# Product-key scores by way of transposed queries instead of a product of the two weights, with another order of the opening loads

## The chip, the cores and the metric

The kernel runs on one core of one Trainium2 chip. The metric is the device time of one execution in microseconds; the time of a kernel is the median of its runs. Everything is computed in float32.

## What is computed

One layer is computed for 1024 prompt tokens and 64 sample tokens: three attention branches (a gated linear one, a forgetting one, a cross-attention into 256 memory tokens) share one input projection, are gated and projected out, and then each token goes through a mixer of 16,384 single-neuron experts, of which it uses 8 x 16.

```
h = rmsnorm(x, g_attn)
gq, gk, gv, gg, ga, fq, fk, fv, ff, mq, gates = split_cols(h @ w_in)
...
proj = einsum('nbtc,ncd->nbtd', stack([o_gla, o_fox, o_mem]), w_branch)
x = x + einsum('btnd,nbtd->btd', sigmoid(gates), proj) @ w_out
x = x + peer_ffn(rmsnorm(x, g_ffn), w_q, sub_keys, u_tab, v_tab)

def peer_ffn(xb):                                      # 8 heads, 128 keys a side, top 16
    q = (xb @ w_q).reshape(blk, 8, 2, 128)
    s = einsum('thpc,hpkc->thpk', q, sub_keys)         # the scores
    s1, i1 = top_k(s[:, :, 0], 16); s2, i2 = top_k(s[:, :, 1], 16)
    top, pos = top_k((s1[..., :, None] + s2[..., None, :]).reshape(blk, 8, 256), 16)
    idx = take_along_axis(i1 * 128 + i2, pos); g = softmax(top)
    a = gelu(einsum('thkd,td->thk', u_tab[idx], xb))
    return einsum('thk,thkd->td', g * a, v_tab[idx])
```

w_q is 1024 x 2048 and sub_keys is 16 x 128 x 128 (8 heads, two sides each). For a head and side, the score is h times w_q's 128 columns times the transposed sub-keys: the two last factors can be multiplied ahead, or the first two first.

## The kernel before, in words

**Units.** The 1088 tokens are nine tiles (eight of 128, one of 64) in four groups: [0], [1, 2], [3, 4, 5], [6, 7, 8]. A group has a *front*, all the work up to its scores, in steps: `in_prep` (norm, h transposed and stored to `hT_sp`), `in_unit` (8 blocks of w_in times each tile), `mix` and `fox` (the branches of a tile, "the mixer" here), `past`, `gate` (8 blocks of gate and branch weights, three steps each), `out` (w_out in two halves, residual, second norm, h transposed again to `hT_out`), and `sco`.

**Scores.** The opening multiplies the two weights of the scores: `pre` steps 6 to 21 load 128 columns of w_q (transposed, `load_wq`), multiply them with the sub-keys of that head and side (eight matmuls of 128x128 on PE, L1165), copy the product (ScalarE for even ones L1388, VectorE for odd ones L1774) and store it to `rw_sp` (SP, L807). A `sco` step (g, k, j) then multiplies `hT_out` of tile j with the k-th quarter of this product: eight matmuls of 512 columns into one of four banks (PA, PB), L1131; `rw_sp` comes through the same two weight buffers as all other weights (`load_item`, an item ahead of its use). The scores are copied and stored to `sc_sp`, from where `load_sc` fetches a head's 256 for the pick.

**Pairs.** Behind the front stand 544 `pair` steps, two experts of every token of a tile each: POOL gathers the 128 rows of an expert's u and v (128x2048 float32) by an indirect DMA into one of eight ring slots (L1815); VectorE takes the dot with u (L1700); ScalarE makes the weight (L1344, L1347, L1355); PE adds up the v rows with a diagonal matrix (L1181), or VectorE does (L1716) for the rows that `rows_apart` puts there: both rows of a pair beside which a long step (`in_unit`, `gate`, `out`, `sco`) stands, else one, none in the last group. The next head's pick (top 16 of each side, of the sums, softmax) stands in four pieces beside a head's pairs.

**Order.** `make_plan` writes the order out: first the front of group 0 with the `pre` steps set in, then `start` (loads of scores, h and residual; the pick of head 0; the first gathers), then the pairs of group g, the front of group g+1 spread beside them by the weights in `front_steps`. The last group's 160 pairs have no front beside them. SP, PE and POOL go through the plan with `walk`; ScalarE and VectorE with `trail`, which does a long step of a pair only behind the expert work of the next pair. Each engine's instructions run in this order, so one that waits holds what stands behind it. All DMAs but the gathers are issued by SP, in one order.

**Places that the change touches on SP.** `in_prep(0, 0)` loads the tokens, a gain and the first two blocks of w_in (`open_run`), and `pre(0)` behind it the memory tokens, their weights w_kv (in pieces of 2 KB) and nine small constants, all on the semaphore `s_pre`, on whose 160 (all ten loads) ScalarE and VectorE wait in `pre(0)`. `gate` at (k, b) = (0, 0) waits for the branches' outputs, loads the second gate block and then the transposed h. w_out is read in pieces of 2 KB, a gate block in rows of 18 KB.

Of the kernel before, what the change touches and what calls it, by code (L numbers as in the profile page):

```python
# [11 lines left out]
D = 1024  # L12
# [36 lines left out]
PRE_MEM, PRE_STEPS = 6, 6 + 2 * HEADS + 1  # L49
# [81 lines left out]
def front_steps(g):  # L131
# [11 lines left out]
    steps += [(("sco", g, k, j), 7.0) for k in range(4) for j in range(n)]  # L143
# [3 lines left out]
def make_plan():  # L147
# [28 lines left out]
def rows_apart():  # L176
# [108 lines left out]
def layer(nc, c, t_in, outs, dram, ctx):  # L285
# [68 lines left out]
    sco = [flat(A0 + 7680 + k * 512, 512) for k in range(3)]  # L354
    gf_bc = flat(A0 + 10752, 1024)
# [29 lines left out]
    def rcube(at, a, b):  # L385
# [17 lines left out]
    proj, hT_sp, x1, h_sp, sc_sp, rw_sp, kT_sp, mkT_sp = dram  # L403
# [70 lines left out]
    def item_used(item):  # L474
# [8 lines left out]
        return s_cmm, 4 * t0 + (k + 1) * n  # L483
# [8 lines left out]
    def trail(front, experts):  # L492
# [3 lines left out]
        for expert, beside in PLAN:  # L496
# [5 lines left out]
            for step in beside:  # L502
                if step[0] in ("in_unit", "gate", "sco") and expert and expert[0] == "pair":
# [20 lines left out]
    def _(sp):  # L524
        def load_item(k):
# [37 lines left out]

        def in_prep(g, p):
            t0, n = first_of(g), len(GROUPS[g])
            if p == 0:
# [5 lines left out]
                sp.dma_start(g_bc[:, :], t_in["g_attn"][0:1, :].broadcast_to([128, D])).then_inc(s_gin, 16)  # L572
# [1338 lines left out]
```

## Time and profile before

| | |
|---|---|
| median of three runs | 4313.7 us (4313.29 to 4313.73) |
| span of the profiled execution | 4314.6 us |
| that execution's own time | 4314.6 us (the span is taken as its time) |
| PE busy | 3156.9 us (73%) |
| VectorE busy | 3013.9 us (70%) |
| ScalarE busy | 1514.2 us (35%) |
| POOL busy | 1223.6 us (28%) |
| bytes moved | 1471.50 MB, 341 GB/s over the span |
| of them gathers (software queue) | 1140.92 MB, 66.5% of the engines' time |

Busy shares are means over stages of different limits, so the table by stretches is to be read first: per window it gives busy time and count of each engine, the clock granted to TensorE as a share of 2.4 GHz, the busy share of the 16 DMA engines and their rate. A row of the timeline gives start and length in us, the engine, the line, what is written from what, how often, and in brackets how long the engine was idle before and what ended that. A float32 matmul of the program shows as two records, so x16 are eight products. SPq is the issuing of DMAs on SyncE. A name such as c_area is a piece of on-chip memory that many buffers share.

### The profile page before, as it was taken

The numbers are of one execution on the slowest core, as the hardware profiler recorded it, in microseconds if no ns is written. First come the engines' busy times: TensorE is split into PE (matmuls) and PEld (weight loads), VectorE is DVE, ScalarE is ACT, GpSimd is POOL, SyncE is SP. The second block draws the span as 40 slices with busy tenths as digits, with TensorE's granted clock in tenths as the row PEclk, the third lists the DMA queues.
The fourth block names the chain that finished last, engine by engine and source line by source line (L and its number), as shares of the span: only waits on it lengthen the run. The fifth ranks groups of instructions, "written<-read, shape, count | busy, mean of one in ns | idle before, by whom it ended". The sixth has DMA issues, their size and how long they took to land. (4 is left out here: it accounts for less than half of the span.)

```text
span 4314.6 us, 32736 instructions
## 1 busy us (share of the span) xinstructions
PE 3156.9 (73%) x9555; PEld 1655.2 (38%) x9555; DVE 3013.9 (70%) x6215; ACT 1514.2 (35%) x3513; POOL 1223.6 (28%) x1122
## 2 busy tenths in 40 slices
PE   5785866985967769977676767658867667777767
PEld 2572345831434445532232444325532222222222
DVE  0213665767877769868897887768868977667687
ACT  1211154423136645422322654434432233333333
POOL 0001111223321222323343222242323444444433
PEclk9897967986977789988798777669978899999999
DMA  4767856989986788989999888788979999999998
GB/s 166 268 222 288 355 191 229 378 335 392 410 319 226 277 313 353 388 321 419 372 412 378 301 305 322 271 334 354 401 303 408 401 414 421 421 415 412 408 372 370
DMA packets 277896, 1471.50 MB, mean 341 GB/s; under 512 B 40581, under 2 KB 91781, under 8 KB 127125
## 3 DMA queue, kind: packets, MB, share of 16 engines
q0 software_dynamic: 156672, 1140.92, 66.5%
q1 hardware_dynamic: 121044, 328.49, 20.4%
q8 instruction: 76, 1.25, 0.1%
q14 instruction: 104, 0.84, 0.1%
HBM read 1408.90 MB, written 60.40 MB: 341 GB/s over the span
## 5 line engine op out<-in xcount | busy, mean ns | idle before, releaser
L1815 POOL DMA_INDIRECT c_ring<-in_uv,l_idx x1088 | 1216.7, 1118 | 3067.6 <-DVE l_ysb L1716 1858.0
L1181 PE MATMUL c_p_y<-c_ring,l_diag 128*128 128x512 f32 (+1 forms) x2152 | 1234.0, 717 | 546.1 <-ACT l_diag L1355 537.5
L1700 DVE CUSTOM_DVE_ANT_0 c_ring<-c_ring,l_h_cur 128x1024 f32<-128x1024 f32 x1088 | 1302.4, 1220 | 353.9 <-DMA c_ring<-in_uv,l_idx 346.0
L1181 PEld LDWEIGHTS c_p_y<-c_ring,l_diag 128*128 128x128 f32 (+1 forms) x2152 | 432.3, 216 | 1207.2 <-ACT l_diag L1355 757.9
L1344 ACT ACTIVATE l_gel<-l_dots 128x2 f32<-128x2 f32 x544 | 110.7, 203 | 1730.7 <-DVE l_dots L1700 1729.4
L1716 DVE SCALAR_TENSOR_TENSOR l_ysb<-c_ring,l_wgt,l_ysb 128x1024 f32<-128x1024 f32 x550 | 705.0, 1282 | 15.1
L1344 ACT ACT_TABLE_LOAD x207 | 265.6, 1283 | 61.2 <-DVE l_dots L1700 57.8
L1347 ACT ACTIVATE l_wgt<-l_gel,l_gw 128x1 f32<-128x1 f32 x1088 | 261.3, 287 | 18.0
L874 PE MATMUL c_PB<-c_area 128*128 128x451 f32 (+1 forms) x576 | 227.0, 549 | 0.9 <-DMA c_area<-in_w_in 0.9
L874 PE MATMUL c_PC<-c_area 128*128 128x451 f32 (+1 forms) x576 | 223.1, 542 | 1.7 <-DMA c_area<-in_w_in 1.7
L1086 PE MATMUL c_PA<-c_area 128*128 128x128 f32 (+3 forms) x512 | 133.2, 417 | 86.4 <-DMA c_area<-hT_sp 58.0
L1355 ACT ACTIVATE l_diag<-c_ident,l_wgt 128x128 f32<-128x128 f32 x474 | 176.4, 397 | 11.3
L874 PEld LDWEIGHTS c_PB<-c_area 128*128 128x128 f32 (+1 forms) x576 | 106.9, 187 | 120.6 <-issue 117.6
L874 PEld LDWEIGHTS c_PC<-c_area 128*128 128x128 f32 (+1 forms) x576 | 105.1, 184 | 118.2 <-issue 114.5
L1086 PEld LDWEIGHTS c_PA<-c_area 128*128 128x128 f32 x512 | 94.4, 205 | 125.5 <-issue 93.9
L1131 PE MATMUL c_PA<-c_area 128*128 128x512 f32 (+1 forms) x288 | 134.0, 625 | 7.0 <-ACT c_area L1310 6.9
L1026 PE MATMUL c_PC<-c_ident,c_area 128*128 128x128 f32 (+2 forms) x328 | 65.6, 315 | 89.1 <-ACT c_area L1288 45.7
L1131 PE MATMUL c_PB<-c_area 128*128 128x512 f32 (+1 forms) x288 | 127.0, 597 | 2.4 <-DMA c_area<-rw_sp 2.4
L1086 PE MATMUL c_PC<-c_area 128*128 128x128 f32 (+3 forms) x512 | 124.9, 398 | 0.0
L1086 PE MATMUL c_PB<-c_area 128*128 128x128 f32 (+3 forms) x512 | 124.6, 397 | 0.0
L1114 PE MATMUL c_PA<-c_area 128*128 128x512 f32 (+1 forms) x192 | 93.5, 645 | 33.1 <-DMA c_area<-in_w_out 23.2
L1086 PEld LDWEIGHTS c_PC<-c_area 128*128 128x128 f32 x512 | 89.6, 194 | 34.8 <-issue 5.3
(275 smaller groups left out, 3628.4 us busy)
## 6 DMA issues: line engine op xcount, KB each, us to landing
c_area<-in_w_gb SPq DMA_DIRECT2D x32, 2304.0 KB, 11.7
c_area<-in_w_in SPq DMA_DIRECT2D x32, 1804.0 KB, 11.4
c_area<-rw_sp SPq DMA_DIRECT2D x16, 2048.0 KB, 11.9
c_ring<-in_uv,l_idx POOLq DMA_INDIRECT x1088, 10.4
c_area<-in_w_out SPq DMA_DIRECT2D x8, 2048.0 KB, 16.2
proj<-c_area SPq DMA_DIRECT2D x64, 225.5 KB, 7.6
c_area<-proj SPq DMA_DIRECT2D x8, 1288.0 KB, 5.7
c_area<-in_x_all SPq DMA_DIRECT2D x16, 512.0 KB, 17.2
```

The source lines that it names most:

```text
L874: ins = mm_(banks[2 + u % 4][:T, :PW], hT_in[:, dt, j * 128:j * 128 + T], w[:, dt * PW:(dt + 1) * PW], start=dt == 0, stop=dt == DT - 1)
L1026: ins = tr_(PC[:widths[b], (b % 4) * 128:(b % 4) * 128 + T], prob[h % 2][:T, b * 128:b * 128 + widths[b]], c.ident[:T, :T])
L1086: mm_(ps[:, 0:N], w[:, at:at + 128], g_hT[:, e, 0:N], start=e == 0, stop=e == DT - 1)
L1114: ins = mm_((PA, PB)[j % 2][:T, half * 512:(half + 1) * 512], mixT[:, dt, j * 128:j * 128 + T], w[:, dt * 512:(dt + 1) * 512], start=dt == ...
L1131: ins = mm_(banks[v % 4][:T, :], hT_out[:, dt, j * 128:j * 128 + T], w[:, dt * 512:(dt + 1) * 512], start=dt == 0, stop=dt == DT - 1)
L1181: ins = mm_(p_y[:T, e * 512:(e + 1) * 512], diag[:, j, :T], ring[:, j, D + e * 512:D + (e + 1) * 512], start=r == 0 and q == 0 and k == 0, ...
L1344: a_(gel[:, c0:c0 + PAIR], dots[:, c0:c0 + PAIR], ACT.Gelu).then_inc(s_ae, 1)
L1347: ins = nc.scalar.mul(wgt[:, c0 + k:c0 + k + 1], gel[:, c0 + k:c0 + k + 1], gw[:, head % 3, c0 + k:c0 + k + 1])
L1355: ins = nc.scalar.mul(diag[:, (n * PAIR + k) % RING, :T], unit[:, :T], wgt[:, c0 + k:c0 + k + 1])
L1700: ins = nc.vector.tensor_tensor_reduce(out=ring[:, j, 0:D], in0=ring[:, j, 0:D], in1=h_cur[i % 2][:, :], scale=1.0, scalar=0.0, op0=ALU.mu ...
L1716: nc.vector.scalar_tensor_tensor(out=y[:T, :], in0=ring[:T, j, D:2 * D], scalar=wgt[:T, col:col + 1], in1=y[:T, :], op0=ALU.mult, op1=ALU. ...
L1815: nc.gpsimd.indirect_dma_start(out=ring[:, j, :], out_offset=None, in_=t_in["uv"][:, :], in_offset=bass.IndirectOffsetOnAxis(ap=idx[:, hea ...
```

## The change

The product of weights goes: the 16 `pre` steps with their loads, copies and stores, and `rw_sp`. Instead each group computes transposed queries. Sixteen `q` steps of a group multiply 128 columns of w_q (eight 128x128 pieces, held still) with `hT_out` of all tokens of the group into bank 4 or 5 (the halves of PC, one for even and one for odd steps), and ScalarE or VectorE copies the result into one of two buffers of four. Behind each four `q` steps (one step later in the plan) stand the `sco` steps: four matmuls of 128x128 per tile. The sub-keys, 1 MB in pieces of 512 bytes, are loaded for each group into the place of x and hn, once these are stored; w_q comes through the weight buffers where `rw_sp` did, as many bytes.

Besides: the eight `pre` steps left stand one plan entry later. The opening loads go out in another order, and the small constants have a semaphore of their own. w_kv and w_out lie in memory by rows of 16 KB. The transposed h is loaded ahead of the second gate block. What `start` did is split: the loads stand behind the last `q` step of group 0 (the first of them waiting for the first store of scores alone), and `early` (pick of head 0, first gathers) stands at the last `sco` of group 0. A pair beside a `q` step counts as long, so 562 instead of 550 rows are summed on VectorE.

```diff
@@ front_steps, make_plan, rows_apart
-    steps += [(("sco", g, k, j), 7.0) for k in range(4) for j in range(n)]
+    for k in range(5):
+        if k < 4:
+            steps += [(("q", g, r), 8 * tokens_of(g) / 600.0) for r in range(4 * k, 4 * k + 4)]
+        if k:
+            steps += [(("sco", g, k - 1, j), 1.5) for j in range(n)]
...
-        at = e if e < 8 else e + 2
-        plan[at] = (("pre", e), plan[at][1])
-    plan.append((("start",), []))
+        plan[e + 1] = (("pre", e), plan[e + 1][1])
+    early = [steps[0] for _, steps in plan].index(("sco", 0, 3, 0))
+    plan[early] = (("early",), plan[early][1])
...
-            long = any(step[0] in ("in_unit", "gate", "out", "sco") for step in beside)
+            long = any(step[0] in ("in_unit", "gate", "out", "q", "sco") for step in beside)
@@ SyncE
-                sp.dma_start(w[:, 0:4096], rw_sp[n]).then_inc(s_w[k % 2], 16)
+                sp.dma_start(w[:, 0:4096], t_in["w_q"][n]).then_inc(s_w[k % 2], 16)
             else:
-                sp.dma_start(w[:, 0:4096].rearrange("p (a b) -> p a b", a=DT),
-                             t_in["w_out"][:, n * 512:(n + 1) * 512].rearrange("(a p) n -> p a n", p=128))\
-                    .then_inc(s_w[k % 2], 16)
+                sp.dma_start(w[:, 0:4096], t_in["w_out"][n]).then_inc(s_w[k % 2], 16)
...
+        def open_memory():
+            sp.dma_start(g_bc[:, :], t_in["g_attn"][0:1, :].broadcast_to([128, D])).then_inc(s_gin, 16)
+            sp.dma_start(m_x[:, :, :], t_in["mem"].rearrange("(a p) d -> p a d", p=128)).then_inc(s_pre, 16)
+            sp.dma_start(m_g[:, :], t_in["mem_g_in"][0:1, :].broadcast_to([128, D])).then_inc(s_pre, 16)
+            load_item(0)
+            for n in range(2):
+                sp.dma_start(m_w[n][:, :, :].rearrange("p a n -> p (a n)"), t_in["w_kv"][n]).then_inc(s_pkv, 16)
+            load_item(1)
...
@@ gate(g, 0, 0) on SyncE
+                sp.dma_start(g_hT[:, :, 0:N], hT_sp3[:, :, t0 * 128:t0 * 128 + N]).then_inc(s_hTl, 16)
                 load_item(ITEM["gate", g, 1])
-                sp.dma_start(g_hT[:, :, 0:N], hT_sp3[:, :, t0 * 128:t0 * 128 + N]).then_inc(s_hTl, 16)
@@ out_ and q_ on SyncE
+                if j == n - 1:
+                    for k in range(t - min(n, 2) + 1, t + 1):
+                        sp.wait_ge(s_spill[k % 2], 32 * (k // 2 + 1))
+                    sp.dma_start(skT[:, :, :], t_in["sub_kT"].rearrange("h c k -> c h k")).then_inc(s_sk, 16)
+
+        def q_(g, r):
+            if r % 4 == 3:
+                next_item(("sco", g, r // 4))
+            if g == 0 and r == 15:
+                load_sc(0)
+                load_sc(1)
+                load_h(0)
+                load_x1(0)
...
@@ TensorE
+        def q_(g, r):
+            N, u = tokens_of(g), 16 * g + r
+            if r % 4 == 0:
+                pe.wait_ge(*item_ready(("sco", g, r // 4)))
+            if r == 0:
+                pe.wait_ge(s_hT2, first_of(g) + len(GROUPS[g]))
+            if r >= 2:
+                pe.wait_ge(s_qev[r % 2], 8 * g + r // 2)
+            w = W[ITEM["sco", g, r // 4] % 2]
+            for dt in range(DT):
+                at = dt * 512 + (r % 4) * 128
+                ins = mm_(banks[4 + r % 2][:, 0:N], w[:, at:at + 128], hT_out[:, dt, 0:N],
+                          start=dt == 0, stop=dt == DT - 1)
+            ins.then_inc(s_qmm, 1)
...
-            for dt in range(DT):
-                ins = mm_(banks[v % 4][:T, :], hT_out[:, dt, j * 128:j * 128 + T], w[:, dt * 512:(dt + 1) * 512],
-                          start=dt == 0, stop=dt == DT - 1)
+            for m_ in range(4):
+                ins = mm_(banks[v % 4][:T, m_ * NK:(m_ + 1) * NK], qT_out[k % 2][:, m_, j * 128:j * 128 + T],
+                          skT[:, 4 * k + m_, :], start=True, stop=True)
             ins.then_inc(s_cmm, 1)
@@ ScalarE (VectorE the same for odd r, into bank 5)
+        def q_(g, r):
+            N = tokens_of(g)
+            if r % 2 == 0:
+                act.wait_ge(s_qmm, 16 * g + r + 1)
+                if r >= 8 and r % 4 == 0:
+                    act.wait_ge(s_cmm, 4 * first_of(g) + (r // 4 - 1) * len(GROUPS[g]))
+                nc.scalar.copy(qT_out[r // 4 % 2][:, r % 4, 0:N], banks[4][:, 0:N]).then_inc(s_qev[0], 1)
...
             if e == 0:
-                act.wait_ge(s_pre, 160)
+                act.wait_ge(s_pre, 32)
```

The first place is SyncE at the start of the opening. Before (in_mem is the memory tokens, in_w_kv their weights):

```order
L562 DMA c_area<-in_x_all 128x1024
L572 DMA c_area<-in_g_attn 128x1024
L533 DMA c_area<-in_w_in 128x3608 x2
L778 DMA c_ring<-in_mem 128x2x1024
L780 DMA c_ring<-in_w_kv 128x8x512 x2
L787 DMA c_ring<-in_mem_g_in 128x1024
L787 DMA l_m_gk<-in_mem_g_k 128x128
```

And of the change:

```order
L560 DMA c_area<-in_x_all 128x1024
L563 DMA c_area<-in_g_attn 128x1024
L564 DMA c_ring<-in_mem 128x2x1024
L565 DMA c_ring<-in_mem_g_in 128x1024
L536 DMA c_area<-in_w_in 128x3608
L568 DMA c_ring<-in_w_kv 128x4096 x2
L536 DMA c_area<-in_w_in 128x3608
L574 DMA l_m_gk<-in_mem_g_k 128x128
```

The memory tokens and their gain moved ahead of the first block of w_in, the second block behind the memory weights.

The second place is SyncE at the end of the opening, where sc_sp is the scores in memory and l_sc a head's scores on the chip. Before:

```order
L540 DMA c_area<-rw_sp 128x4096 [waits l_cmm]
L749 DMA sc_sp<-c_area 128x512 [waits l_cev1]
L533 DMA c_area<-in_w_in 128x3608 [waits l_cmm]
L749 DMA sc_sp<-c_area 128x512 [waits l_cev0]
L533 DMA c_area<-in_w_in 128x3608 [waits l_cmm]
L749 DMA sc_sp<-c_area 128x512 [waits l_cev1]
L756 DMA l_sc<-sc_sp 128x256 [waits l_cput2,l_cput1,l_cput0]
L756 DMA l_sc<-sc_sp 128x256
```

And of the change:

```order
L761 DMA c_area<-in_sub_kT 128x16x128 [waits l_spill0]
L540 DMA c_area<-in_w_q 128x4096 [waits l_qmm] x2
L776 DMA sc_sp<-c_area 128x512 [waits l_cev0]
L536 DMA c_area<-in_w_in 128x3608 [waits l_qmm]
L776 DMA sc_sp<-c_area 128x512 [waits l_cev1]
L536 DMA c_area<-in_w_in 128x3608 [waits l_qmm]
L785 DMA l_sc<-sc_sp 128x256 [waits l_cput0]
L785 DMA l_sc<-sc_sp 128x256
L792 DMA l_h_cur<-h_sp 128x1024 [waits l_spill0]
L800 DMA l_ysb<-x 128x1024 [waits l_spill0]
L776 DMA sc_sp<-c_area 128x512 [waits l_cev0]
L776 DMA sc_sp<-c_area 128x512 [waits l_cev1]
```

The loads of scores now stand ahead of the last two stores of scores, but still behind a block of w_in; the load of the sub-keys is new.

The third place is PE at the scores of tile 0. Before:

```order
L1131 MATMUL c_PA<-c_area 128x512 [waits l_hT2,l_x1,l_w0]
L1131 MATMUL c_PA<-c_area 128x512 x7
L1131 MATMUL c_PA<-c_area 128x512 [waits l_w1]
...
L1131 MATMUL c_PB<-c_area 128x512 [waits l_w1]
```

And of the change, around the first score step (l_qev0 and l_qev1 count the copies of queries on ScalarE and VectorE):

```order
L1124 MATMUL c_PC<-c_area 128x128 [waits l_qev0]
L1124 MATMUL c_PC<-c_area 128x128 x7
L1124 MATMUL c_PC<-c_area 128x128 [waits l_qev1]
L1124 MATMUL c_PC<-c_area 128x128 x7
L1141 MATMUL c_PA<-c_area 128x128 [waits l_x1,l_sk,l_qev1,l_qev0]
L1141 MATMUL c_PA<-c_area 128x128 x3
L1124 MATMUL c_PC<-c_area 128x128 [waits l_qev0,l_w0]
```

Each query step waits for the copy of the step two before it; the score step waits for the copies of the queries just made.

## Rows read from the trace of the kernel before

**Rows 1.** Table by stretches (window, length, busy per engine, PEclk, DMA share, GB/s)
```profile
401.00:1049.00 648.00, 492.60 (x1630) 304.50 (x1630) 420.86 (x824) 226.04 (x472) 136.13 (x128) 0.82 0.81 314
1904.00:1992.00 88.00, 82.24 (x187) 36.13 (x188) 75.45 (x130) 18.39 (x53) 27.93 (x26) 0.98 1.00 401
3471.00:4300.00 829.00, 606.12 (x1268) 223.21 (x1268) 589.96 (x1471) 285.21 (x894) 346.57 (x324) 0.97 1.00 410
```

**Rows 2.** Timeline of the opening, ScalarE and PE
```profile
39.80 1.06 ACT L1364 ACTIVATE c_ring<-c_ring 128x1024 f32<-128x1024 f32 x1 [30.75 <-DMA c_gm_bc<-in_mem_g_q]
51.99 7.30 PE L874 MATMUL c_PB<-c_area 128*128 128x451 f32 x16
137.71 6.33 PE L874 MATMUL c_PC<-c_area 128*128 128x451 f32 x16 [1.25 <-DMA c_area<-in_w_in]
154.44 0.38 PE L892 MATMUL c_PC<-c_ident,c_area 128*16 128x128 f32 x1 [5.11 <-DMA l_V<-proj]
```

**Rows 3.** Table by stretches, the opening's loads and first projections
```profile
8.00:24.00 16.00, 0.00 (x0) 0.00 (x0) 0.00 (x0) 1.04 (x1) 0.00 (x0) 1.00 0.94 365
52.00:80.00 28.00, 28.00 (x74) 13.59 (x74) 0.63 (x1) 2.56 (x3) 0.00 (x0) 1.00 0.49 168
```

**Rows 4.** Lines of the opening (0 to 396): busy, mean ns, idle before and releasers
```profile
L1165 PE MATMUL c_p_y<-c_ring 128*128 128x128 f32 x256 | 42.8, 336 | 25.6 <-ACT c_ring L1388 10.3 <-DVE c_ring L1774 9.3 <-DMA c_ring<-in_w_qT 6.0
L1150 PE MATMUL c_p_y<-c_ring 128*128 128x512 f32 x64 | 27.8, 592 | 0.0
L1774 DVE COPY c_ring<-c_p_y 128x1024 f32<-128x1024 f32 x8 | 9.8, 1222 | 26.7 <-PE c_p_y L1165 16.7 <-DMA rw_sp<-c_ring 10.0
L1388 ACT COPY c_ring<-c_p_y 128x1024 f32<-128x1024 f32 x8 | 8.1, 1010 | 40.9 <-PE c_p_y L1165 29.2 <-DMA rw_sp<-c_ring 11.7
```

**Rows 5.** Table by stretches, two stretches of the mixer of tile 0
```profile
175.00:192.00 17.00, 16.09 (x140) 14.27 (x140) 6.99 (x18) 9.22 (x16) 0.00 (x0) 1.00 0.64 204
192.00:212.00 20.00, 7.04 (x40) 6.56 (x39) 4.69 (x10) 3.79 (x9) 0.00 (x0) 0.64 0.79 275
```

**Rows 6.** PE where a gate or w_out starts: timeline, and the page's group
```profile
246.33 3.75 PE L1086 MATMUL c_PA<-c_area 128*128 128x128 f32 x16 [11.09 <-DMA c_area<-hT_sp]
2907.82 6.16 PE L1086 MATMUL c_PA<-c_area 128*128 128x320 f32 x16 [25.84 <-issue]
3178.86 9.74 PE L1114 MATMUL c_PA<-c_area 128*128 128x512 f32 x16 [18.06 <-DMA c_area<-in_w_out]
...
L1086 PE MATMUL c_PA<-c_area 128*128 128x128 f32 (+3 forms) x512 | 133.2, 417 | 86.4 <-DMA c_area<-hT_sp 58.0
```

**Rows 7.** DMA issues: count, KB each, median us from issue to landing
```profile
c_area<-in_w_gb SPq DMA_DIRECT2D x32, 2304.0 KB, 11.7
c_area<-in_w_out SPq DMA_DIRECT2D x8, 2048.0 KB, 16.2
```

**Rows 8.** Timeline of the end of the opening, PE, SP and POOL
```profile
341.73 16.93 PE L1131 MATMUL c_PA<-c_area 128*128 128x512 f32 x32 [1.19 <-ACT c_area L1310]
368.20 7.13 PE L1131 MATMUL c_PB<-c_area 128*128 128x512 f32 x16 [1.27 <-DMA c_area<-rw_sp]
383.38 0.80 SPq L756 DMA_DIRECT2D l_sc<-sc_sp  x2
395.57 1.12 POOL L1815 DMA_INDIRECT c_ring<-in_uv,l_idx  x1 [388.28 <-DVE l_gw L1690]
```

**Rows 9.** Prices: groups of the page, and one PE row of the timeline
```profile
L1131 PE MATMUL c_PA<-c_area 128*128 128x512 f32 (+1 forms) x288 | 134.0, 625 | 7.0 <-ACT c_area L1310 6.9
L1131 PE MATMUL c_PB<-c_area 128*128 128x512 f32 (+1 forms) x288 | 127.0, 597 | 2.4 <-DMA c_area<-rw_sp 2.4
...
830.67 3.62 PE L1086 MATMUL c_PC<-c_area 128*128 128x256 f32 x16
...
L1716 DVE SCALAR_TENSOR_TENSOR l_ysb<-c_ring,l_wgt,l_ysb 128x1024 f32<-128x1024 f32 x550 | 705.0, 1282 | 15.1
L1114 PE MATMUL c_PA<-c_area 128*128 128x512 f32 (+1 forms) x192 | 93.5, 645 | 33.1 <-DMA c_area<-in_w_out 23.2
```

More of the change, by code:

```diff
@@ L354, in layer @@
     sco = [flat(A0 + 7680 + k * 512, 512) for k in range(3)]
+    qT_out = [cube(A0 + 9216 + k * 1536, 4, 384) for k in range(2)]
+    skT = cube(A0, 16, NK)
     gf_bc = flat(A0 + 10752, 1024)
@@ L502, in trail @@
             for step in beside:
-                if step[0] in ("in_unit", "gate", "sco") and expert and expert[0] == "pair":
+                if step[0] in ("in_unit", "gate", "q", "sco") and expert and expert[0] == "pair":
                     left.append(step)
@@ L840, in _ @@
         walk({"in_prep": in_prep, "in_unit": in_unit_, "mix": mix, "fox": fox,
-              "past": past, "gate": gate, "out": out_, "sco": sco_},
-             {"pre": pre, "start": start, "pair": pair, "end": end}, True)
+              "past": past, "gate": gate, "out": out_, "q": q_, "sco": sco_},
+             {"pre": pre, "pair": pair, "end": end}, True)
     @block.tensor
@@ L1158, in pre @@
                 ins.then_inc(s_pp, 1)
-            r = e - PRE_MEM
-            if 0 <= r < 16:
-                if r == 0:
-                    pe.wait_ge(s_psk, 16)
-                pe.wait_ge(s_wq[r % 3], 16 * (r // 3 + 1))
-                for dt in range(DT):
-                    ins = mm_(p_y[:, dt * 128:(dt + 1) * 128], wq[r % 3][:, dt * 128:(dt + 1) * 128], skT[:, r, :],
-                              start=True, stop=True)
-                ins.then_inc(s_pp, 1)
         def pair(i, r, q):
@@ L1186, in _ @@
         walk({"in_prep": in_prep, "in_unit": in_unit_, "mix": mix, "fox": fox,
-              "past": past, "gate": gate, "out": out_, "sco": sco_}, {"pre": pre, "pair": pair}, True)
+              "past": past, "gate": gate, "out": out_, "q": q_, "sco": sco_}, {"pre": pre, "pair": pair}, True)
     @block.scalar
@@ L1382, in pre, with early @@
                 nc.scalar.copy(m_mkT[:, :], p_y[:, :]).then_inc(s_pe, 1)
-            r = e - PRE_MEM - 1
-            if r >= 0 and r % 2 == 0:
-                act.wait_ge(s_pp, e - 1)
-                if r >= 2:
-                    act.wait_ge(s_rw[0], 16 * (r // 2))
-                nc.scalar.copy(rw[0][:, :, :], h3(p_y[:, :], DT)).then_inc(s_pe, 1)
-        def start():
+        def early():
             soften(0)
@@ L1404, in _ @@
         trail({"in_prep": in_prep, "in_unit": in_unit_, "mix": mix, "fox": fox,
-               "past": past, "gate": gate, "out": out_, "sco": sco_}, {"pre": pre, "start": start, "pair": pair})
+               "past": past, "gate": gate, "out": out_, "q": q_, "sco": sco_}, {"pre": pre, "early": early, "pair": pair})
     @block.vector
@@ L1634, in sco_, with q_ @@
                 nc.vector.tensor_copy(sco[v % 3][:T, :], banks[v % 4][:T, :]).then_inc(s_cev[1], 1)
+        def q_(g, r):
+            N = tokens_of(g)
+            if r % 2:
+                dve.wait_ge(s_qmm, 16 * g + r + 1)
+                if r >= 8 and r % 4 == 1:
+                    dve.wait_ge(s_cmm, 4 * first_of(g) + (r // 4 - 1) * len(GROUPS[g]))
+                nc.vector.tensor_copy(qT_out[r // 4 % 2][:, r % 4, 0:N], banks[5][:, 0:N]).then_inc(s_qev[1], 1)
         def best_of_side(n, p):
@@ L1790, in _ @@
         trail({"in_prep": in_prep, "in_unit": in_unit_, "mix": mix, "fox": fox,
-               "past": past, "gate": gate, "out": out_, "sco": sco_}, {"pre": pre, "start": start, "pair": pair, "end": end})
+               "past": past, "gate": gate, "out": out_, "q": q_, "sco": sco_}, {"pre": pre, "early": early, "pair": pair, "end": end})
     @block.gpsimd
@@ L1829, in pair @@
                 gather(n)
-        walk({}, {"start": start, "pair": pair}, False)
+        walk({}, {"early": early, "pair": pair}, False)
 def program(nc, t, out):
```

110 lines of the change are left out of this document (40 added, 70 removed).

## The prediction

> **What bounds the kernel now.** I read the table by stretches first. The time has two parts: an opening up to the first gather at 395.6 us [rows 8], in which no expert row is fetched, and 544 pairs. After 3471 us, where no front runs beside the pairs, the DMA share is 1.00 at 410 GB/s; beside the front of group 1 it is only 0.81 at 314 GB/s, so there the front's stalls stop the ring. But during the scores of group 2 (1904 to 1992) it is 1.00 again, with PE busy 82 of 88 us [rows 1]. So a microsecond saved in the opening counts in full, one in the pairs only where DMA idles, and work on the scores is mostly covered.
>
> Next the timeline of the opening. ScalarE starts on the memory tokens at 39.80, 30.75 us idle, released by the last of the small constants although it needs only the tokens and one gain. The first projection block starts on PE at 51.99 and the last ends at 137.71 + 6.33 = 144.04; the mixer starts at 154.44 [rows 2]. The table of that stretch shows that PE is never idle between 52 and 80, and that the loads ran at 365 GB/s from 8 to 24 [rows 3]. The lines of the opening show the product of weights: 42.8 us of PE and 25.6 us idle ahead of it; its copies wait 11.7 (ScalarE) and 10.0 us (VectorE) for stores of the product [rows 4]. Last, the waits of PE at each group's gate: 11.09 us in the opening, 86.4 in all four, of them 58.0 for the load of the transposed h, which stands behind 2.36 MB of gate weights in SP's queue; the last group's 25.84 are at the same place, named "issue" [rows 6].
>
> **Opening loads and projections: -30 us.** In the new order tokens, gains and memory (2.62 MB) lie ahead of the first weight block (1.85 MB): 4.47 MB at 365 GB/s are 12.2 us, so it lands near 8 + 12.2 + 2 = 22 us, the 2 being my estimate of start and landing. Memory weights (4.19 MB) and the second block follow: 10.5 MB are 28.8 us, so the second lands at 39. The first block then runs long before, and the rest is PE's: one block at 7.30 after the idle wait, six at 6.33, the two memory products at 27.8 [rows 2, 4], an estimated 2 for transposes: 39 + 75 = 114 instead of 144. If the loads run at full share from their start it ends near 109, if the second block waits for all constants or a later block for its buffer, near 122: -22 to -35.
>
> **Mixer without the product: -22 us.** The mixer of tile 0 runs from 154.44 to 246.33 - 11.09 = 235.24, 80.8 us [rows 2, 6], and 13 of the 16 product groups stand in it. Below, the saving is what their copies waited for stores, all in this stretch by their places, 21.7 us, less what other waits take over (to -15). Above, it is the product's whole PE time there, 13/16 of 68.4 = 55 us, which can't be reached because the mixer's own chain (square, sum, root, transpose, scores, softmax) stays. I take 22, near the waits, since PE's granted clock was 1.00 where it was busy 16.1 of 17 us and 0.64 where 7.0 of 20 [rows 5]: without the product PE idles more, and its many short steps run nearer 1.2 than 2.4 GHz. Range -15 to -32. The Trainium skill (TensorE: Matmul & The Clock Gate, "What's actually happening") says that the throttled state is the default and activity lifts it; by that the mixer gives back clock, as I assume, and if the clock held it would be about -31 and the sum 9 lower.
>
> **Transposed h ahead of the second gate block, in the opening: -6 us.** 2.36 MB at 365 to 410 GB/s are 5.8 to 6.5 of the 11.09 us. The gate's second block then lands later by 0.5 MB, covered by the first block's three steps.
>
> **End of the opening: -2 us.** Before, the last score product ended at 368.20 + 7.13 = 375.33 and the first gather went out at 395.57: 20.2 us, of which 8 until SP loads the scores (it waits for the last score store, behind a weight block) and some 10 for the pick [rows 8]. Now PE has 16 query steps and four short score steps. Eight products of 256 columns took 3.62 us [rows 9], so of 128 columns 1.8; up to the last query this is 16 x 1.8 + 2 x 0.9 = 30.6 us, plus the same slow start and weight waits as before (33.6 us for 28.5 of work): no gain. SP asks for the first scores right behind the last query, but behind a weight block of 1.85 MB in its queue, 4.6 us at 401 GB/s; I put their landing 8 us behind, the pick and gather 10.5: 18.5 against 20.2. If they pass the block it is -7, if the queries wait for copies +4. Group 1's tokens are now asked for behind the last two score stores; they are wanted only beside the first pair, so I cost this at nothing, or up to 5, half of what a projection or gate block takes to land [rows 7].
>
> **Pairs: -20 us.** (a) Transposed h first, three gates: each is idle about 24 us ((58.0 - 11.09 + 25.84) / 3); without 2.36 MB ahead I take 8 of it (at 410 GB/s alone 5.8, by the 11.7 us that such a block takes to land [rows 7] at most 12): -24. (b) w_out in whole rows of 16 KB instead of pieces of 2 KB: it landed in 16.2 us, the gate block in rows of 18 KB in 11.7 though larger [rows 7]; PE waited 23.2 us for it in all, 18.06 of them in group 3 [rows 6, 9]. I take -15, between 0 and -20. (c) PE: the queries of 1088 tokens are 16 x 3.62 x 1088/256 = 246 us, the scores 144 products at 0.23 = 33, 279 against 134.0 + 127.0 = 261 [rows 9]; 14 of the 18 more lie beside pairs, where DMA is the bound: between 0 and +14, I take +6. (d) The sub-keys are loaded per group, 1 MB at 401 GB/s: 2.6 us each, +8 in three groups. (e) Steps are smaller, so more pairs have one beside them, and 562 instead of 550 value rows go to VectorE, 1282 ns each [rows 9]: 0 to +15, I take +5. Sum -20, between -44 and +25. The weights of the queries are as many bytes as the product's were.
>
> **Sum.** -30 - 22 - 6 - 2 - 20 = -80. The profiled execution's span is 4314.6 us, 0.9 above the median of the three runs; 4314.6 - 80 = 4234.6 in the span, **4234 us** as a run.
>
> **Rivals.**
> - *The pairs give it back* (0.15). Pairs are bound by DMA after each stall, so shorter stalls only empty the ring sooner, and (c) to (e) stay: for it the share of 1.00 in most stretches, against it the 0.81 beside group 1's front. -60 in the opening, +5 to +25: 4254 to 4278, middle 4266.
> - *Row length does not matter* (0.15). Then (b) is 0, as both queues are served by the same engines; for it speaks that w_out waited long only in one group of four; against it the landing times. 4234 + 15 = 4249. The Trainium skill (DMA: Bandwidth & Descriptors, "Queues, rings and completion order") says that an engine turns between queues by packets of many descriptors, so short rows would lose nothing.
> - *The mixer's chain shrinks more* (0.12): -32 there, -35 in the projections, the pairs as summed: 4219; with the full 44 in the pairs 4195.
> - *The first weight blocks are the bound* (0.08): the second block behind 4.19 MB of memory weights comes so late, and later ones so close behind, that the projections gain only 10: 4254.
> - *Slower* (0.05): queries have two banks instead of four, and their copies stand on ScalarE and VectorE behind the next pair's work. If PE waits for them in each couple of queries, and VectorE for PE, a pair's time is lost per couple: 24 couples beside pairs at 6.8 us (88 us for 26 gathers, so 13 pairs [rows 1]) are +163, 4397. It decides once a couple loses over 80/24 = 3.3 us. Against it: PE's couple takes 7 to 10 us, longer than a pair's two dots and weights, so a copy is mostly done when its bank is wanted.
>
> **How the numbers follow.** Forecast 0.45 as summed, with its terms' errors 4215 to 4255. The range takes in rivals one to four and the bounds: **4195 to 4285**; left out are the slow case, deeper savings in all parts at once, and a pair part worse than +25. Two runs of this kernel are told apart from about 0.2% (8.6 us). All cases but the slow one lie over 25 us below 4313.7, with some chance that two bad ends meet: faster 0.93, same 0.02, slower 0.05.
>
> **What would show it.** First gather near 336 us; first projection block near 22 to 25, last ending near 114; mixer about 59 us long at a clock under 0.8; at the gates PE idle near 16 us instead of 24; scores and queries at a DMA share near 1. A first gather above 360, or a DMA share under 0.9 during the queries with PE waiting for copies, would make the prediction wrong.

## The result and the profile after

The changed kernel takes **4274.8 us** (median of four runs, 4273.0 to 4280.29) against 4313.72: 0.9911 of the kernel before, 95% interval 0.9898 to 0.9924. It is 39 us faster where 80 were forecast. The profiled execution has a span of 4278.5 us. On the two chips of the experiments the kernel before spread from 4293 to 4324 us, so kernels are compared by their ratio to it; 0.001 is 4.3 us. Two of these ratios differ clearly only from about 0.0025 (10 us).

The opening came out as forecast. The timeline of the changed kernel (columns as in [rows 2]; only these lines of it):

```profile
17.72 1.06 ACT L1373 ACTIVATE c_ring<-c_ring 128x1024 f32<-128x1024 f32 x1 [3.54 <-DMA c_ring<-in_mem_g_in]
22.03 9.22 PE L869 MATMUL c_PB<-c_area 128*128 128x451 f32 x16 [4.24 <-DMA c_area<-in_w_in]
111.58 6.33 PE L869 MATMUL c_PC<-c_area 128*128 128x451 f32 x16 [1.77 <-DMA c_area<-in_w_in]
128.08 0.38 PE L887 MATMUL c_PC<-c_ident,c_area 128*16 128x128 f32 x1 [10.16 <-DMA l_V<-proj]
189.43 3.75 PE L1081 MATMUL c_PA<-c_area 128*128 128x128 f32 x16 [4.77 <-DMA c_area<-hT_sp]
337.13 1.12 POOL L1822 DMA_INDIRECT c_ring<-in_uv,l_idx  x1 [329.85 <-DVE l_gw L1701]
```

ScalarE starts on the memory tokens at 17.72 instead of 39.80; the projections end at 111.58 + 6.33 = 117.9 instead of 144.0 [rows 2]; the mixer runs from 128.08 to 189.43 - 4.77 = 184.7, 56.6 us instead of 80.8; the gate waits 4.77 us instead of 11.09 [rows 6]; the first gather goes out at 337.13 (forecast: near 336) instead of 395.57 [rows 8]. That is 58.4 us. So the loss lies in the pairs: 4278.5 - 337.1 = 3941.4 us, where they took 4314.6 - 395.6 = 3919.0, 22 more where 20 fewer were forecast. In a second profile of the change (below) they took 3925.2. Both are far from 3899.

The lines of PE at the gates and at w_out, and the issues of their loads, of the changed kernel:

```profile
L1081 PE MATMUL c_PA<-c_area 128*128 128x128 f32 (+3 forms) x512 | 132.4, 415 | 64.7 <-issue 57.2 <-DMA c_area<-hT_sp 4.8 <-DMA c_area<-in_w_gb 2.7
L1109 PE MATMUL c_PA<-c_area 128*128 128x512 f32 (+1 forms) x192 | 89.7, 624 | 12.5 <-DVE c_area L1609 10.5 <-DMA c_area<-in_w_out 2.1
...
c_area<-in_w_gb SPq DMA_DIRECT2D x32, 2304.0 KB, 11.5
c_area<-in_w_out SPq DMA_DIRECT2D x8, 2048.0 KB, 11.0
c_area<-hT_sp SPq DMA_DIRECT2D x1, 1536.0 KB, 20.8
c_area<-hT_sp SPq DMA_DIRECT2D x1, 1280.0 KB, 25.6
c_area<-hT_sp SPq DMA_DIRECT2D x1, 1024.0 KB, 14.4
```

The wait for w_out fell from 23.2 to 2.1 us [rows 9], that at the gates from 86.4 to 64.7 [rows 6] (61.0 in the second profile). Both are shorter, and yet the pairs are not. Beside pairs the transposed h takes 14 to 26 us to land, though the second gate block now stands behind it and it is smaller than such a block.

The mixer of the opening in the kernel before (columns as in [rows 1]):

```profile
154.00:236.00 82.00, 58.95 (x387) 53.29 (x387) 31.73 (x68) 32.01 (x67) 0.00 (x0) 0.78 0.68 220
```

Now the same table of the change: first the mixer of the opening, then the stretches with queries and scores of groups 1 to 3, from PE's first to its last such product:

```profile
128.00:185.00 57.00, 35.47 (x179) 27.90 (x179) 24.10 (x61) 26.35 (x60) 0.00 (x0) 0.62 0.19 67
...
840.40:914.80 74.40, 67.00 (x321) 58.79 (x322) 54.79 (x109) 13.80 (x41) 20.90 (x18) 0.93 0.91 349
1849.60:1960.80 111.20, 101.13 (x352) 63.23 (x352) 102.80 (x183) 22.12 (x68) 41.01 (x34) 0.93 1.00 407
3210.30:3344.90 134.60, 94.18 (x354) 64.49 (x352) 126.44 (x218) 25.83 (x85) 51.65 (x43) 0.88 0.96 376
```

The three are 320 us, and PE is busy in 262 of them. What they would be without the new scores, the third experiment shows: 268.

The lines of the query products (L1124) and of the scores (L1141):

```profile
L1124 PE MATMUL c_PC<-c_area 128*128 128x128 f32 (+3 forms) x1024 | 261.4, 418 | 56.4 <-ACT c_area L1340 25.7 <-DVE c_area L1645 24.1 <-ACT c_area L1311 6.6
L1141 PE MATMUL c_PB<-c_area 128*128 128x128 f32 (+1 forms) x144 | 19.1, 285 | 3.9 <-DVE c_area L1637 3.4 <-issue 0.5
L1141 PE MATMUL c_PA<-c_area 128*128 128x128 f32 (+1 forms) x144 | 19.1, 283 | 4.2 <-issue 4.2
```

Together they take 299.6 us of PE, where the scores before took 261.0 [rows 9]: 39 more, and term (c) had 18. L1340 and L1645 are the copies of queries on ScalarE and VectorE, for which PE waits some 50 us.

### The profile page after: what moved, and what is told of

Its sections match the earlier page's. It is cut to its first block and busy times, and to the rows that moved or that the text cites. A ratio compares the mean times of both kernels' runs of the same rounds, so it can differ in the third digit from the quotient of the medians.

```text
span 4278.5 us, 33642 instructions
## 1 busy us (share of the span) xinstructions
PE 3132.1 (73%) x9987; PEld 1728.7 (40%) x9987; DVE 3031.9 (71%) x6251; ACT 1506.5 (35%) x3521; POOL 1234.4 (29%) x1122
## 5 line engine op out<-in xcount | busy, mean ns | idle before, releaser
L1182 PE MATMUL c_p_y<-c_ring,l_diag 128*128 128x512 f32 (+1 forms) x2104 | 1195.7, 712 | 544.6 <-ACT l_diag L1364 529.5
L1182 PEld LDWEIGHTS c_p_y<-c_ring,l_diag 128*128 128x128 f32 (+1 forms) x2104 | 421.4, 215 | 1182.7 <-ACT l_diag L1364 737.3
L1727 DVE SCALAR_TENSOR_TENSOR l_ysb<-c_ring,l_wgt,l_ysb 128x1024 f32<-128x1024 f32 x562 | 720.6, 1282 | 16.2
L1124 PE MATMUL c_PC<-c_area 128*128 128x128 f32 (+3 forms) x1024 | 261.4, 418 | 56.4 <-ACT c_area L1340 25.7
L1124 PEld LDWEIGHTS c_PC<-c_area 128*128 128x128 f32 x1024 | 185.2, 203 | 130.9 <-DVE c_area L1645 29.5
L1081 PE MATMUL c_PA<-c_area 128*128 128x128 f32 (+3 forms) x512 | 132.4, 415 | 64.7 <-issue 57.2
L869 PEld LDWEIGHTS c_PB<-c_area 128*128 128x128 f32 (+1 forms) x576 | 109.1, 191 | 133.0 <-issue 121.7
L1081 PE MATMUL c_PC<-c_area 128*128 128x128 f32 (+3 forms) x512 | 124.5, 397 | 0.0
L1021 PEld LDWEIGHTS c_PC<-c_ident,c_area 128*128 128x128 f32 (+2 forms) x328 | 45.8, 167 | 159.2 <-issue 78.7
L1081 PEld LDWEIGHTS c_PC<-c_area 128*128 128x128 f32 x512 | 89.5, 194 | 35.4 <-issue 6.0
## 6 DMA issues: line engine op xcount, KB each, us to landing
c_area<-in_w_gb SPq DMA_DIRECT2D x32, 2304.0 KB, 11.5
```

Of the source, the lines that this page charges most:

```text
L869: ins = mm_(banks[2 + u % 4][:T, :PW], hT_in[:, dt, j * 128:j * 128 + T], w[:, dt * PW:(dt + 1) * PW], start=dt == 0, stop=dt == DT - 1)
L1021: ins = tr_(PC[:widths[b], (b % 4) * 128:(b % 4) * 128 + T], prob[h % 2][:T, b * 128:b * 128 + widths[b]], c.ident[:T, :T])
L1081: mm_(ps[:, 0:N], w[:, at:at + 128], g_hT[:, e, 0:N], start=e == 0, stop=e == DT - 1)
L1124: ins = mm_(banks[4 + r % 2][:, 0:N], w[:, at:at + 128], hT_out[:, dt, 0:N], start=dt == 0, stop=dt == DT - 1)
L1182: ins = mm_(p_y[:T, e * 512:(e + 1) * 512], diag[:, j, :T], ring[:, j, D + e * 512:D + (e + 1) * 512], start=r == 0 and q == 0 and k == 0, ...
L1727: nc.vector.scalar_tensor_tensor(out=y[:T, :], in0=ring[:T, j, D:2 * D], scalar=wgt[:T, col:col + 1], in1=y[:T, :], op0=ALU.mult, op1=ALU. ...
```

## The experiments

Besides times, one table is used throughout. It is worked out from each profile: the length in us of a stretch of the three groups whose front stands beside pairs. "Mixers" is from PE's last projection product to its first gate product (so it holds the wait at the gate), "w_out" from its first product to the first of the scores, "scores" as above, by group and in all.

| kernel | ratio to before (95%) | median us | mixers | w_out | scores |
|---|---|---|---|---|---|
| before | 1 | 4306 to 4314 | 1155 | 247 | 58 + 89 + 124 = 271 |
| the change | 0.9911 (0.9898 to 0.9924) | 4274.8 | 1142 | 222 | 74 + 111 + 135 = 320 |
| the change again | 0.9911 (0.9898 to 0.9924) | 4269.9 | 1133 | 222 | 75 + 109 + 135 = 319 |
| 1 transposed h behind | 0.9980 (0.9966 to 0.9993) | 4299.5 | 1153 | 224 | 75 + 109 + 135 = 318 |
| 2 w_out in pieces | 0.9934 (0.9918 to 0.9951) | 4279.8 | 1130 | 235 | 74 + 111 + 136 = 321 |
| 3 product kept | 0.9853 (0.9834 to 0.9873) | 4245.7 | 1135 | 228 | 58 + 88 + 122 = 268 |
| 4 long rows | 0.9851 (0.9832 to 0.9870) | 4237.9 | 1101 | 217 | 74 + 111 + 135 = 320 |
| 5 plan weights | 0.9876 (0.9856 to 0.9897) | 4253.4 | 1123 | 223 | 70 + 95 + 138 = 303 |
| 6 copies at once | 0.9893 (0.9872 to 0.9913) | 4261.2 | 1124 | 224 | 65 + 111 + 135 = 312 |
| 7 no sub-key reload | 0.9901 (0.9881 to 0.9921) | 4266.4 | 1125 | 220 | 75 + 110 + 136 = 321 |
| 8 half queries | 0.9892 (0.9871 to 0.9912) | 4260.3 | 1144 | 216 | 68 + 115 + 134 = 317 |
| 9 all cuts | 0.9817 (0.9800 to 0.9833) | 4228.8 | 1119 | 223 | 48 + 90 + 136 = 275 |
| 10 queries not long | 0.9911 (0.9898 to 0.9924) | 4272.7 | 1138 | 221 | 79 + 113 + 128 = 320 |
| 11 rows and weights | 0.9803 (0.9779 to 0.9826) | 4219.4 | 1103 | 218 | 70 + 97 + 137 = 303 |
| 12 product and rows | 0.9810 (0.9791 to 0.9830) | 4225.7 | 1118 | 227 | 58 + 87 + 124 = 269 |
| 13 mixer weights | 0.9791 (0.9771 to 0.9811) | 4216.6 | 1225 | 197 | 66 + 102 + 122 = 290 |

**1. The transposed h behind the second gate block again.** My first reading of the trace (theory A) was that the order is worth little, since the shorter waits brought no shorter pairs.

```diff
-                sp.dma_start(g_hT[:, :, 0:N], hT_sp3[:, :, t0 * 128:t0 * 128 + N]).then_inc(s_hTl, 16)
                 load_item(ITEM["gate", g, 1])
+                sp.dma_start(g_hT[:, :, 0:N], hT_sp3[:, :, t0 * 128:t0 * 128 + N]).then_inc(s_hTl, 16)
```

> The changed kernel with the transposed h again behind the second gate block. Theory A (the order of the two loads is worth little beside the pairs: the transposed h goes in 1024 pieces of 1 to 1.5 KB, which take turns with gathered rows of 8 KB, and that sets its 16 to 21 us): +5 to +12 us on 4274.8, most of it in the opening; wait of PE at the gates up by 6 to 8 each, but no more than 2 us of it in the time of a group's pairs. Theory B (as predicted: 8 us each of three gates and 6 in the opening): +30, 4305. Theory C (beside pairs no shorter wait counts, DMA is the bound): +5, the opening's alone.

It gave 0.9980, 30 us over the change (22 to 38 by the two intervals): theory B, and A and C fell. PE's idle time at the gates went from 64.7 to:

```profile
L1081 PE MATMUL c_PA<-c_area 128*128 128x128 f32 (+3 forms) x512 | 132.9, 416 | 91.9 <-issue 77.6 <-DMA c_area<-hT_sp 11.4 <-DMA c_area<-in_w_gb 2.9
```

27 us of wait are 30 us of time: here a wait of PE in a front counts about in full. In experiments 2 and 4 it counts in part: 17 us of wait are 10, and 33 are 26.

**2. w_out in pieces of 2 KB again** (the two lines of the change undone).

> The changed kernel with w_out read in pieces of 2 KB again. Theory A (pieces take turns with gathered rows, so long rows land earlier, and PE's wait in the last front counts): +12 to +18 us on 4274.8, landing 16 us instead of 11, a wait of about 18 us of PE in the last group's front. Theory C: 0 to +3.

10 us over the change, about 1 to 19 by the two intervals, with the stretch of w_out 13 longer: theory A, by a little less than the 12 to 18 that it said. The wait is back:

```profile
L1111 PE MATMUL c_PA<-c_area 128*128 128x512 f32 (+1 forms) x192 | 91.7, 636 | 29.9 <-DMA c_area<-in_w_out 19.3 <-DVE c_area L1611 10.6
...
c_area<-in_w_out SPq DMA_DIRECT2D x8, 2048.0 KB, 16.4
```

**3. The product of weights kept.** The kernel before with `open_memory`, the semaphore of the constants, both layouts and the order of the transposed h from the change; `pre` steps 0 to 7 one entry later.

> The kernel before with the opening's loads, the layouts of w_kv and w_out and the order of the transposed h of the change, but with the product of weights and its scores, and the first pick behind the scores. It tells the price of the score route. Theory A: first gather near 355 (30 for the projections, 6 for the gate, the mixer with the product as long as before), pairs 15 to 20 us shorter than before (w_out) and so 35 to 40 shorter than in the changed kernel: 4253 to 4263. Theory B (both fetch edits as predicted): 4238 to 4243. Theory C: pairs as before, 4275 to 4280, and the 22 us that the changed kernel's pairs lost are the score route's alone.

It is faster than the change: 0.9853, near theory B. Its first gather goes out at 368.48, 13 us later than the 355 expected, so its pairs take 4244.0 - 368.5 = 3875.5 us, 43 fewer than before (forecast for the two fetch edits: 39), and 50 to 66 fewer than in the change's two profiles. So the price of the new scores beside pairs is 50 to 66 us, by single profiles. Its stretches of scores, to be held against the change's three rows above:

```profile
862.30:920.50 58.20, 57.80 (x129) 25.40 (x130) 45.15 (x82) 10.28 (x30) 18.89 (x16) 0.96 0.96 380
1860.00:1947.80 87.80, 86.28 (x196) 37.61 (x196) 76.06 (x126) 16.46 (x51) 28.41 (x26) 0.98 1.00 406
3195.00:3316.70 121.70, 106.52 (x226) 40.95 (x224) 107.94 (x194) 25.97 (x82) 48.00 (x41) 0.93 0.99 393
```

268 us with PE busy 251; the change has 320 with 262. The 12 us by which PE is busier are a difference of two: queries and scores take 265 us in the change's stretches where the scores take 231 here, 34 more where 14 were forecast, and the value rows that went to VectorE took 21 off PE. The stretches grew by 52. In groups 1 and 2 PE was all but full before anything was added, 57.80 of 58.20 and 86.28 of 87.80 us. POOL's counts tell a second reason: 16 + 26 + 41 gathers against 18 + 34 + 43, so six more pairs' worth stand in the change's stretches, which ran at a DMA share near 1 already. In group 2, at a share of 1.00 in both, a gather takes 3.4 us here and 3.3 there, so its eight more are some 26 us.

**4. The transposed h in long rows.** In the trace one such load took 20.8 us beside gathered rows of 8 KB. Store and load were put by group, one row per partition:

```diff
-                sp.dma_start(g_hT[:, :, 0:N], hT_sp3[:, :, t0 * 128:t0 * 128 + N]).then_inc(s_hTl, 16)
+                sp.dma_start(g_hT(g).rearrange("p a b -> p (a b)"), hT_rows(g)).then_inc(s_hTl, 16)
```

> The changed kernel with the transposed h stored and loaded by group in rows of 4 to 12 KB, one per partition, instead of eight pieces of 512 B to 1.5 KB. Theory A: the load lands in 6 to 9 us instead of 12 to 21, PE's wait at the gates falls by 8 to 12 in each of three groups, and 15 to 25 us of that are gained: 4250 to 4260. Theory C: waits fall as much, but the time by 5 at most: 4270 to 4275.

0.9851, 26 us under the change, a little more than theory A said. The same issues now, and PE's wait at the gates:

```profile
c_area<-hT_sp SPq DMA_DIRECT2D x1, 1536.0 KB, 10.7
c_area<-hT_sp SPq DMA_DIRECT2D x1, 1280.0 KB, 10.2
c_area<-hT_sp SPq DMA_DIRECT2D x1, 1024.0 KB, 8.6
...
L1085 PE MATMUL c_PA<-c_area 128*128 128x128 f32 (+3 forms) x512 | 132.9, 416 | 31.5 <-issue 24.1 <-DMA c_area<-hT_sp 4.8 <-DMA c_area<-in_w_gb 2.5
```

Are short pieces slow by themselves, or only beside the gathers? The opening, where nothing is gathered, tells: there the 0.5 MB of the transposed h took 4.0 us in pieces of 512 B and 4.1 in long rows, and w_out 7.8 us in rows of 16 KB and 7.8 to 7.9 in pieces of 2 KB (experiment 2). Beside pairs the load in pieces varies with what is gathered meanwhile, group 2's from 11.5 to 20.8 us between profiles of kernels with the same load; the last group's, ahead of the second gate block, took 21 to 27 us each time in pieces and 8 to 10 in long rows.

**5. Weights of the plan.** A query step and its scores weigh more in the plan than the scores before did, and the plan spreads pairs by weight: beside the scores stand 7, 16 and 21 pairs instead of 6, 13 and 20.

```diff
-            steps += [(("q", g, r), 8 * tokens_of(g) / 600.0) for r in range(4 * k, 4 * k + 4)]
+            steps += [(("q", g, r), 1.375 * n) for r in range(4 * k, 4 * k + 4)]
```

> The changed kernel with the weight of a query step cut so that queries and scores of a group weigh in the plan what the scores did before (1.375 per tile and step). It puts 6, 14 and 21 pairs beside the scores instead of 7, 16 and 21 (before: 6, 13, 20), the others go back beside gates, w_out and mixers. The kernel with the product kept showed that the score route costs some 60 us beside the pairs. Theory D (pairs were moved out of stretches where the front stalls the DMA, where they ran for nothing, to the scores, where DMA was full already, at some 6.5 us each): 3 to 4 pairs back, -15 to -28 on 4275 (4247 to 4260). Theory E (PE waits for the copies of queries, out of two banks): 0 to -5. Theory F (sub-keys, small steps and VectorE rows, each for itself): 0 to -5.

0.9876, 15 us under the change (5 to 25 by the two intervals). Its scores are 17 us shorter (-4, -16, +3), nearly all in group 2:

```profile
1841.30:1936.50 95.20, 95.19 (x352) 60.36 (x352) 82.25 (x137) 19.16 (x59) 30.12 (x27) 0.98 1.00 396
```

It has 27 gathers instead of 34. The DMA share is still 1.00, and PE is now busy from end to end, so both are at their limit.

**6. Copies of queries at their place** ("q" taken out of the steps that `trail` puts off).

> The changed kernel with the copies of queries done on ScalarE and VectorE at their place, not behind the next pair's expert work. PE's 56 us of waits ahead of the query products fall to under 20 by each theory. Theory E: -15 to -30 on 4275, the scores of groups 1 and 3 shorter by 5 to 12 each. Theory D: within 5, or slower by up to 10 where VectorE now waits for PE ahead of a pair's dots.

0.9893, 8 us under the change, which is not clear of the scatter, and group 1 alone is shorter, by 9 (with 16 gathers in it instead of 18). PE's idle time ahead of the query products fell only from 56.4 to 45.4 us, so under 20 was wrong.

**7. Sub-keys loaded for group 0 alone**, so that the scores of the other groups are computed with other numbers.

> The changed kernel without the loads of the sub-keys in groups 1 to 3 (that space then holds other numbers, so scores and experts of these groups are others; as many rows are gathered). Theory F: 2.6 to 4 us of DMA each, and w_q behind them earlier: -8 to -15 on 4275. Theories D and E: -3 to -8.

0.9901, within the intervals of the change; the stretches stay, so nothing speaks for theory F.

**8. Half of the query products left out in groups 1 to 3.**

> The changed kernel with half of each query's products left out in groups 1 to 3 (other queries and experts there, as many rows gathered): it takes 113 us of PE from the stretches with queries. If PE sets these stretches, they are 30 to 60 us shorter in all, 4215 to 4245; if they are set by DMA or by the pairs' expert work, 5 to 12 us: 4262 to 4270.

0.9892, 8 us, again not clear of the scatter; group 1 is 6 shorter, group 2, with its 34 gathers, is not. So PE's added work alone doesn't set the stretches.

**9. All four cuts at once**, since each may only uncover the next.

> The changed kernel with the four cuts at once: weights of the query steps, copies at their place, no reload of the sub-keys and half of each query's products (the last two in groups 1 to 3; other scores and experts there). If PE, copies, sub-keys and plan together make the 50 us by which the stretches with queries and scores are longer than with the product kept (320 against 268), and each alone only hides the next, they fall to 265 to 275 and the time to 4215 to 4230. If VectorE sets them (theory H), they stay at 285 to 300, 4235 to 4245.

0.9817; the table of its stretches:

```profile
835.40:883.30 47.90, 40.06 (x192) 34.06 (x192) 40.66 (x69) 10.77 (x32) 14.69 (x13) 0.92 0.95 374
1836.00:1926.30 90.30, 63.05 (x224) 40.58 (x224) 81.39 (x135) 18.09 (x56) 31.34 (x26) 0.82 1.00 411
3159.30:3295.60 136.30, 68.97 (x224) 45.32 (x224) 127.49 (x219) 26.41 (x85) 51.75 (x42) 0.70 0.95 371
```

The sum of 275 is what the first theory said, but by luck: group 1 fell too far and group 3 not at all. Group 1 falls to 48 us, below the 58 with the product kept (with 13 gathers instead of 16), so there PE and its copies set the length; group 2 to 90, at a DMA share of 1.00 with PE busy 63 us, so there the pairs that are left set it at a full DMA. Group 3 doesn't move, although PE's busy time fell from 94 to 69: VectorE is busy 127.49 of 136.30.

**10. VectorE in group 3.** A pair beside a query step alone counts as short, so that 535 instead of 562 value rows go to VectorE.

```diff
-            long = any(step[0] in ("in_unit", "gate", "out", "q", "sco") for step in beside)
+            long = any(step[0] in ("in_unit", "gate", "out", "sco") for step in beside)
```

> The changed kernel in which a pair beside a query step alone counts as short, so that 535 instead of 562 value rows are summed on VectorE, the others on PE. VectorE was busy 126 of 135 us in the third stretch of queries and scores, 110 of 124 before. Theory H (VectorE sets these stretches in group 3): that stretch falls by 8 to 15, the time by 10 to 20, 4252 to 4262. If PE sets them, it grows: 4275 to 4290. Neither: within 4 of the change.

```profile
843.90:922.40 78.50, 71.90 (x333) 61.00 (x334) 50.98 (x106) 14.92 (x44) 18.47 (x18) 0.94 0.83 319
1855.20:1968.60 113.40, 113.38 (x392) 68.36 (x392) 92.11 (x176) 26.73 (x81) 39.20 (x34) 0.98 0.99 396
3223.70:3351.70 128.00, 112.57 (x410) 73.28 (x408) 110.07 (x204) 31.67 (x99) 52.28 (x43) 0.93 0.99 397
```

Group 3 falls by 7 us, a little less than the 8 to 15 that the theory said, and its DMA share rises to 0.99; groups 1 and 2, where PE takes those rows, grow by 4 and 2. The time stays, so the theory held for the stretch of group 3 alone. With long rows and cut weights as well, group 3 fell again, from 137 to 128 us, and the others grew; the time was 0.9825 (0.9813 to 0.9838), no gain over experiment 11 and over what either theory said.

> Long rows of the transposed h, cut weights, and pairs beside query steps counted as short (536 rows on VectorE). Theory H: 4200 to 4212; else 4215 to 4230.

The change itself was run beside these:

> The changed kernel as it is, beside the others on one chip: 0.991 of the kernel before by every theory, 4267 to 4275. Its stretches with queries and scores of groups 1 to 3: 74, 111 and 135 us, 320 in all, as in its first profile; the second mixer 370 to 387.

**11 and 12. The best of both routes.** Long rows with cut weights, and long rows with the product kept.

> The transposed h in long rows and the cut weights of the query steps together. Theory D: 4238 less 15 to 28, 4210 to 4223. Theories E, F: 4233 to 4238.

> The kernel with the product of weights kept (with the other edits of the change), and the transposed h in long rows. Row length gave 31 to 35 us in the changed kernel. If it gives as much here, 4246 - 31 = 4215, level with the rows and cut weights together (4219), so the score route of the change is worth nothing even with its plan mended; if the shorter mixer of the change hid something, 4225 or more.

0.9803 and 0.9810: the same. With its plan mended, the score route gains nothing over the product; it is 30 to 38 us ahead at the first gather (338.73 against 368.48 in experiment 3 and 376.35 in 12) and loses as much in the scores (303 against 269). Copies at their place added nothing to experiment 11 (0.9822, 0.9800 to 0.9844):

> Long rows, cut weights, and the copies of queries at their place. The copies alone gave 8 to 10 us. If that adds, 4209 to 4212; if the cut weights already took the pairs that it helped, 4216 to 4220.

**13. Mixers with weight 4.5.**

> Long rows, cut weights, and mixer steps with a weight of 4.5 instead of 3 in the plan: 17, 47 and 83 pairs stand beside the mixers instead of 13, 36 and 68. Theory D (pairs beside stalls cost nothing, beside full stretches some 6 us): 30 pairs moved, -50 to -150 on 4219, 4070 to 4170, if the mixers keep their length. Rival G (the mixers are long because the pairs beside them hold their engines): mixers longer by as much as was moved, 4210 to 4230.

0.9791, no clear gain: the mixers grew from 1103 to 1225 us with 30 more pairs beside them. Pairs beside stalls are not free, and that half of theory D fell; the other half, that a pair beside full stretches costs its time, stands by experiment 5.

## Why the prediction was wrong

- **Opening: right.** Loads -26 (forecast -30), mixer -24 (-22), transposed h -6.3 (-6), end 18.9 against 20.2 us (-2). The granted clock of the mixer fell where the product was gone, as assumed: it was 0.78 with PE busy 59 of 82 us, and is 0.62 with PE busy 35.5 of 57, both means between the two levels of 1.2 and 2.4 GHz. The Trainium skill (TensorE: Matmul & The Clock Gate, "What's actually happening") says that the throttled state is the default and activity lifts it; the trace agrees.
- **Term (a), the order of the transposed h: right in time.** -24 and -6 were forecast; undoing it costs 30. The waits themselves moved less: 57 and 53 us at the three gates in the change's two profiles, where 73 stood and about 48 were forecast.
- **Term (b), w_out: right in kind.** -15 forecast, 10 measured. The rival that row length does not matter fell, by this and more by the transposed h: the last group's took 25.6 us in pieces and 10.2 in rows, beside gathers. There I had read the rule of the Trainium skill (DMA: Bandwidth & Descriptors, "Queues, rings and completion order"), that an engine turns between queues by packets of descriptors, to mean that short rows lose nothing. The landing times speak for the other reading: where turns go by number, the queue with shorter rows moves fewer bytes in each. The DMA records of the traces fit it: while the last group's 1024 pieces of 1.25 KB loaded, 995 gathered rows of 8 KB went by, and beside its 128 long rows 323; in groups 1 and 2, 427 and 642 against 1024 pieces. How an engine chose is not shown.
- **Terms (c) to (e), the scores beside pairs: this step failed.** +19 was forecast, 50 to 66 measured. The prediction put queries beside pairs at +6, since "14 of the 18 more lie beside pairs, where DMA is the bound", and took from a DMA share of 1.00 that "work on the scores is mostly covered". The work was larger, 34 us beside pairs and not 14, and there was little room to cover it: the row that showed the share of 1.00 had PE busy 82 of 88 us too [rows 1]. And a full DMA covers only other engines' work; pairs that a plan adds to such a stretch cost their time, and the plan adds them by weights, a cost that the prediction did not have. By group:
  - Group 1, 16 us longer: PE's busy time grew by 9 us and its idle time by 7, ahead of query products that wait for copies (experiments 6 and 9).
  - Group 2, 23 us longer: eight more gathers at a full DMA. Cut weights gave 16 back, after which PE is busy throughout (experiment 5); with PE's work halved as well the stretch is 90 us, against 88 with the product kept (experiment 9).
  - Group 3, 13 us longer: VectorE, with 41 value rows to sum there instead of 31. Fewer rows gave 7 back (experiment 10), where term (e) had put all of that at 5.
- **The rivals.** 4274.8 lies in the interval of "the pairs give it back", but its mechanism, that shorter waits only empty the ring sooner, is refuted by experiment 1. The slow rival had a right place, the waits of PE for copies, some 50 us ahead of the query products; but with the copies at their place the stretch of group 1 is 9 us shorter and the time 8, not clear of the scatter, where the rival needed 80.
- **The bounds.** Two of them don't follow from the prediction's terms: the pairs' own bounds add up to -48 and +20, where -44 and +25 stand, and the first rival begins at 4259, not 4254.

Still open: the other 6 of the 13 us in group 3. They are as long as the two more gathers that stand there take (43 in 128.0 us against 41 in 121.7, both at a DMA share of 0.99), but no run took these out alone. Open too are the few us by which stretches outside the scores differ between the change and experiment 3; single profiles of one kernel differ by as much (the second mixer took 387 and 379 us in the change's two, 5 of the 8 in the wait for the transposed h).

## What to carry to other kernels

A resource at a share of 1.00 covers other engines' work only as far as these have idle time beside it, and never more of its own work: read both shares in the row, and where a plan places work by weights, count what a new weight moves before pricing the step itself. A wait of an in-order engine beside a stream can count in full though the mean shares say that the stream is the bound: undo it alone to know how much. And a load that races a stream of long rows should go in rows as long.

## What was not expected of the hardware

Beside the gathers, the landing time of a load went by its row length more than by its size: the last group's 1.25 MB of transposed h took 25.6 us in pieces of 1.25 KB (21 to 27 in all profiles with that order of loads) and 10.2 in rows of 10 KB; 2 MB of w_out 16.4 in pieces of 2 KB and 11.0 in rows of 16 KB; a gate block of 2.25 MB in rows of 18 KB 11.5. In the opening, with no gathers, it made no difference: w_out landed in 7.8 us either way.
